# Key stage tile by tile, and inputs loaded with the first modulation blocks, in a two-block network on one core

### Which function is being tuned?

```python
def first_block(x, c, ctx, c_ctx, ada_w, ada_b, norm_mix, w_in, ...):
    for l in range(DEPTH):
        m_lat = jnp.split((jax.nn.silu(c) @ ada_w[l] + ada_b[l])[:, None, :], 6, axis=-1)
        m_ctx = jnp.split(jax.nn.silu(c_ctx) @ ada_w[l] + ada_b[l], 6, axis=-1)
        h = modulate(rmsnorm(x, norm_mix[l]), m_lat[0], m_lat[1])
        hc = modulate(rmsnorm(ctx, norm_mix[l]), m_ctx[0], m_ctx[1])
        f, p, q, k, v, gates = split_proj(h @ w_in[l])
        ...                                   # attention, Fourier and pooling branches, merge
        h2 = modulate(rmsnorm(x, norm_ffn[l]), m_lat[3], m_lat[4])
        x = x + m_lat[5] * peer(h2, peer_wq[l], peer_keys[l], peer_u[l], peer_v[l])
        ...                                   # in layer 0 the same for ctx

def peer(h, wq, sub_keys, u_tab, v_tab):      # for each of 128 tokens at a time:
    q = (xc @ wq).reshape(C, 8, 2, 128)
    s = jnp.einsum('chpd,hpnd->chpn', q, sub_keys)
    s1, i1 = lax.top_k(s[:, :, 0], 16)
    s2, i2 = lax.top_k(s[:, :, 1], 16)
    ...                                       # the best 16 of the 256 sums per head: eidx, top
    g = jax.nn.softmax(top, axis=-1)
    a = jax.nn.gelu(jnp.einsum('chkd,cd->chk', u_tab[eidx], xc))
    return jnp.einsum('chk,chkd->cd', g * a, v_tab[eidx])
```

### What does the change do?

At the start, the two tiles of x, the small vectors and the two tiles of ctx are issued in the setup stage, which squares, scales and transposes x; the fourth modulation block gets a place of its own in `proj`, so that all four load at once; the 26 small transfers and the 1.8 MB of tables move from `ada_stage` to the head of the projection stage. In the unhosted key stages each item is one tile of one head side, in the order block 0 and 1 for tile 0, block 0 for tile 1, blocks 2 and 3 for tile 0, then the rest of tile 1; the fourth query block takes the first one's slot; the last indices of tile 0 are worked out inside the stage and `last_picks` goes. Ahead of the experts stage 9 rows are gathered in layer 0 and 12 in layer 1, as before: 3 or 5 at once, 4 more when the fourth query block is used up, the others at the stage's last product, in another order of slots; before, 4 or 6 were gathered within the stage and the others beside `last_picks`. Two pairs of modulation blocks move from the key stage to `attend` and `norm`, and those in the projection stand later. The transposes that turn rows back are put among the key items. The core of the diff:

```diff
     plan_ada()
+    beside_ring[len(plan) - 1] = (RING, proj[:, 0:SLOT], None, False)
     for _ in range(2):
...
             slot = beside_ring[n_load][0]
+            if plan[n_load][0][0] == "ada":
+                turn = (turn + 1) % RING
         else:
-            skips = plan[n_load][0] == ("conv", 0, 0) or plan[n_load][0][0] == "wq" and plan[n_load][0][2] == 3
+            skips = plan[n_load][0] == ("conv", 0, 0)
             turn = (turn + (2 if skips and n_load not in guest_loads else 1)) \
                 % (2 if n_load in guest_loads else RING)
...
             sp.dma_start(common, io["common"]).then_inc(*packs_loaded.one(16))
+            for t in range(2):
+                sp.dma_start(stream[:, t, :], io["x"][0, t * P:t * P + P, :]).then_inc(*latents_loaded.one(16))
...
+            for t in range(2):
+                sp.dma_start(stream[:, 2 + t, :], io["ctx"][0, t * P:t * P + P, :]).then_inc(*loaded.one(16))
             issue_loads(sp)
...
                     pe.transpose(psum[:, a, 0:rows], row_packs[0:rows, a, :], ident[0:rows, 0:rows]).then_inc(*products.one())
+                turn_raw(pe, 0)
...
                 dve.memset(soft, 0.0).then_inc(*step_v.one())
+                scale_pair(dve, 0)
                 vector(dve)
...
-                act.wait_ge(*step_v.at(7))
+                squares(act, latents_loaded, 0)
+                squares(act, loaded, 1)
+                act.wait_ge(*columns_known[0])
...
-    def load_inputs(sp):
-
-        for t in range(2):
-            sp.dma_start(stream[:, t, :], io["x"][0, t * P:t * P + P, :]).then_inc(*loaded.one(16))
-            sp.dma_start(stream[:, 2 + t, :], io["ctx"][0, t * P:t * P + P, :]).then_inc(*loaded.one(16))
-
...
     def load_beside(sp):
-        load_inputs(sp)
-        small_queue.append(small_loads(sp))
-        sp.wait_ge(*loaded.now())
-        issue_loads(sp, islice(small_queue[0], 8), 3)
-        more_of_small(sp)
-
-    def more_of_small(sp):
-        for _ in islice(small_queue[0], 6):
+        issue_loads(sp)
+
+    def await_small(sp):
+        for _ in small_loads(sp):
             pass
-
-    def rest_of_small(sp):
-        for _ in small_queue[0]:
-            pass
-
-    def await_small(sp):
-        rest_of_small(sp)
         issue_loads(sp)
         sp.wait_ge(*small_loaded.now())
...
+    def squares(act, arrived, s):
+        act.wait_ge(*arrived.now())
+        for t in (2 * s, 2 * s + 1):
+            act.activation(mixed_v[:, t, :], stream[:, t, :], ACT.Square,
+                           accum_out=stats[:, t:t + 1]).then_inc(*gated.one())
+
+    def scale_pair(dve, s):
+        t0 = 2 * s
+        if s == 0:
+            dve.wait_ge(*gated.at(2))
+        inverse_root(dve, stats[:, 16 + t0:18 + t0], stats[:, t0:t0 + 2], stats[:, 32:38], DM)
+        for t in (t0, t0 + 1):
+            dve.tensor_scalar(mixed_v[:, t, :], stream[:, t, :], stats[:, 16 + t:17 + t], None,
+                              ALU.mult).then_inc(*scaled.one())
...
             for b in range(4):
-                if b == 3:
-                    turn_raw(pe, 0)
+                if b == 2:
...
-            for s in range(2):
-                scale_pair(dve, s)
-            for g in range(0, 8, 2):
+            for g in (0, 2):
                 dst, src = raw_part(g)
-                dve.wait_ge(*filled.at(g + 1))
+                dve.tensor_copy(dst, src).then_inc(*read_v.one())
+            scale_pair(dve, 1)
+            for g in (4, 6):
+                dst, src = raw_part(g)
+                dve.wait_ge(*filled.at(g - 3))
                 dve.tensor_copy(dst, src).then_inc(*read_v.one())
             dve.wait_ge(*products.at(5))
...
-            dve.wait_ge(*read_v.at(2))
-            dve.wait_ge(*read_a.at(2))
-            for k in range(KD):
-                x = turned_s[0][:, k, :]
-                dve.tensor_scalar(x, x, first_gain(0, k, 0), first_shift(0, k, 0), ALU.mult, ALU.add).then_inc(*step_v.one())
+            dve.wait_ge(*read_v.at(4))
+            dve.wait_ge(*read_a.at(4))
+            for s, k in [(0, k) for k in range(KD)] + [(1, k) for k in range(2)]:
+                x = turned_s[s][:, k, :]
+                dve.tensor_scalar(x, x, first_gain(0, k, s), first_shift(0, k, s), ALU.mult, ALU.add).then_inc(*step_v.one())
...
+    TILE_FIRST = ((0, 0), (1, 0), (0, 1), (2, 0), (3, 0), (3, 1), (1, 1), (2, 1))
+    BLOCK_FIRST = ((0, 0), (1, 0), (2, 0), (3, 0), (3, 1))
...
-        split = (3,)
-        items = [(4 * b + j, t, n) for b in range(4) for t, n in (((0, 1), (1, 1)) if b in split else ((0, 2),)) for j in range(4)]
+        order = BLOCK_FIRST if hosted() else TILE_FIRST
+        items = [(4 * b + j, t, 1 if (b, 1) in order else 2) for b, t in order for j in range(4)]
+        first_item = [4 * [b_ for b_, _ in order].index(b) for b in range(4)]
+        last_item = [4 * max(i for i, (b_, _) in enumerate(order) if b_ == b) + 3 for b in range(4)]
...
+            n0, freed = len(used) + 1, {}
+            assert [plan[n0 + b][0] for b in range(4)] == [("wq", l, b) for b in range(4)]
...
-                if h % 4 == 0 and t0 == 0:
-                    w = take(pe, ("wq", l, h // 4))
+                w = slot_view(n0 + h // 4)
+                if i == first_item[h // 4]:
+                    pe.wait_ge(*landing[n0 + h // 4])
...
-                if h % 4 == 3 and t0 + nt == 2:
-                    release()
+                if i == last_item[h // 4]:
+                    freed[h // 4] = products.now()
                 if i >= 1:
                     dot(pe, i - 1)
+                if i in rows_at:
+                    turn_row_back(pe, rows_at.index(i))
             dot(pe, last)
-            turn_rows_back(pe)
+            used.extend(freed[b] for b in range(4))
             if l == 1:
                 turn_memory(pe)
...
             dve.wait_ge(*step_v.now())
+            if not hosted():
+                pair_indices(dve, 2 * s, PEER_HEADS - 2)
+                dve.wait_ge(*step_v.now())
+                write_picks(dve, l, 2 * s, 2 * TOPK, PICKS)
...
-    def last_picks(l, t):
-
-
-        open_stage()
-
-        def vector(dve):
-            pair_indices(dve, t, PEER_HEADS - 2)
-            dve.wait_ge(*step_v.now())
-            write_picks(dve, l, t, 2 * TOPK, PICKS)
-
-        run_stage(vector=vector)
...
-    slot_no = ([r % ROWS for r in range(MORE_FROM)] + [(ROWS + r) % MORE_ROWS for r in range(THIRD - MORE_FROM)]
+    first_order = [6, 7, 8, 0, 1, 2, 3, 4, 5, 9]
+    late_order = [6, 7, 8, 11, 12, 0, 1, 2, 3, 4, 5, 10, 9]
+    slot_no = ([first_order[r % ROWS] for r in range(MORE_FROM)] + [(ROWS + r) % MORE_ROWS for r in range(THIRD - MORE_FROM)]
                + [late_order[r % MORE_ROWS] for r in range(4 * PICKS)])
     landing_no = [slot_no[:r + 1].count(u) for r, u in enumerate(slot_no)]
...
-    def rows_beside_keys(pool, wq0, rows):
+    def rows_beside_keys(pool, wq3, after_lent, after_products, rows):
+
 
         pool.wait_ge(*picked_first.now())
-        pool.wait_ge(*used[wq0])
         for row in range(rows):
-            issue_row(pool, rows_used.total + row, 0, 0, row)
-        begun[0] = rows
-
-    def rows_beside_picks(pool, keys_done, rows):
-
-        pool.wait_ge(*keys_done)
-        for row in range(begun[0], rows):
+            if row == after_lent:
+                pool.wait_ge(*used[wq3])
+            if row == after_products:
+                pool.wait_ge(*products.now())
             issue_row(pool, rows_used.total + row, 0, 0, row)
         begun[0] = rows
...
-        quads.host(project_, (1, 3, 5, 7))
+        quads.host(project_, (2, 5, 8, 11))
         quads.host(branch, (0,))
         quads.host(merge, (1, 5, 9, 13, 17))
         quads.host(turn)
-        quads.host(attend, (4, 18))
+        quads.host(attend, (4, 11, 18))
         quads.host(merge_late, (1, 3))
         turn, out_, norm, keys = to_keys(0, 0, True)
         quads.host(turn, (0,))
         quads.host(out_, (1, 3))
-        quads.host(norm, (0,))
-        wq0 = len(used) + 1
-        quads.host(keys, (3, 8), then_rows=lambda pool: rows_beside_keys(pool, wq0, 4))
-        keys_done = products.now()
-        quads.host(lambda: last_picks(0, 0), then_rows=lambda pool: rows_beside_picks(pool, keys_done, 9))
+        quads.host(norm, (0, 0))
+        wq3 = len(used) + 4
+        quads.host(keys, then_rows=lambda pool: rows_beside_keys(pool, wq3, 3, 7, 9))
...
-        wq0_ = len(used) + 1
-        quads.host(keys, then_rows=lambda pool: rows_beside_keys(pool, wq0_, 6))
-        keys_done_ = products.now()
-        quads.host(lambda: last_picks(1, 0), then_rows=lambda pool: rows_beside_picks(pool, keys_done_, 12))
+        wq3_ = len(used) + 4
```

More of the change, by code:

```diff
@@ L10 @@
 from contextlib import ExitStack
-from itertools import accumulate, islice
+from itertools import accumulate
 import numpy as np
@@ L148, in build_kernel @@
     lent = area("lent", SLOT)
-    row_packs = mixed[:, 0:384].rearrange("p (a b) -> p a b", a=3)
```

(88 more changed lines are left out.)

### What did one profiled run look like?

The page is one execution under the profiler, slowest core; times in us unless marked ns, Lnnn a source line. Parts: engine busy times, 40 slices in busy tenths (PEclk is TensorE's granted clock), DMA queues, the critical chain, the costliest instruction groups (busy, mean ns, idle before and its releaser), DMA issues. The chain is left out here.

```text
span 3567.3 us, 30576 instructions
## 1 busy us (share of the span) xinstructions
PE 2666.3 (75%) x8773; PEld 1343.5 (38%) x8773; DVE 2342.4 (66%) x5334; ACT 705.1 (20%) x1885; POOL 1483.5 (42%) x1582
## 2 busy tenths in 40 slices
PE   6998667876798667863287877098418899999998
PEld 3444633223462232211022463042102365565555
DVE  1232887988887778889855467977895546424642
ACT  1021100322123200310132220022003214311331
POOL 0000265775546665767773026667677400000000
PEclk8999888996899888996698988599659999999999
DMA  8657599999999999999998259999999853334322
GB/s 316 247 172 260 213 396 392 406 392 336 395 398 365 371 404 403 409 389 367 409 409 305 83 195 404 409 392 409 407 410 409 313 189 134 118 107 145 133 95 77
DMA packets 345649, 1086.52 MB, mean 305 GB/s; under 512 B 32656, under 2 KB 41356, under 8 KB 338188
## 3 DMA queue, kind: packets, MB, share of 16 engines
q0 software_dynamic: 227216, 849.45, 60.9%
q1 hardware_dynamic: 118268, 235.12, 18.7%
HBM read 1080.21 MB, written 4.24 MB: 304 GB/s over the span
## 5 line engine op out<-in xcount | busy, mean ns | idle before, releaser
L2447 ACT ACTIVATE heads<-common,dots 128x128 f32<-128x128 f32 x768 | 289.2, 398 | 627.5 <-PE psum L2463 490.1
L2503 POOL DMA_INDIRECT lent<-in_peer_u_dram,picks_u x274 | 258.3, 943 | 342.9 <-DVE picks_u L2199 172.0
L2413 DVE SCALAR_TENSOR_TENSOR lent<-lent,psum 128x1024 f32<-128x1024 f32 x274 | 326.3, 1218 | 40.0 <-DMA lent<-in_peer_u_dram,picks_u 35.1
L1214 PE MATMUL psum<-ring,turned 128*128 128x512 f32 (+1 forms) x800 | 327.5, 569 | 24.4 <-DMA ring<-in_w_out_dram 6.4
L2463 PE MATMUL psum<-lent,heads 128*128 128x512 f32 x524 | 283.3, 634 | 41.9 <-DMA lent<-in_peer_v_dram,picks_u 29.4
L2463 PE MATMUL psum<-proj,heads 128*128 128x512 f32 x374 | 206.9, 647 | 136.6 <-ACT heads L2447 113.3
L2503 POOL DMA_INDIRECT lent<-in_peer_v_dram,picks_u x262 | 254.1, 970 | 104.4 <-issue 38.3
L1884 PE MATMUL psum<-ring,turned 128*128 128x512 f32 x512 | 238.6, 625 | 43.4 <-DVE mixed L1938 21.7
L2421 DVE SCALAR_TENSOR_TENSOR psum<-lent,dots,psum 128x512 f32<-128x512 f32 x262 | 197.7, 755 | 93.1 <-DMA lent<-in_peer_v_dram,picks_u 83.0
L2463 PE MATMUL psum<-turned,heads 128*128 128x512 f32 x258 | 143.8, 646 | 153.3 <-ACT heads L2447 131.0
L2413 DVE SCALAR_TENSOR_TENSOR proj<-proj,psum 128x1024 f32<-128x1024 f32 x195 | 233.8, 1219 | 30.7 <-DMA proj<-in_peer_u_dram,picks_u 24.5
(11 more groups left out here) (416 smaller groups left out, 4686.3 us busy)
## 6 DMA issues: line engine op xcount, KB each, us to landing
ring<-in_w_in_dram SPq DMA_DIRECT2D x37, 2048.0 KB, 9.1
ring<-in_peer_wq_dram SPq DMA_DIRECT2D x10, 2048.0 KB, 14.6
lent<-in_w_in_dram SPq DMA_DIRECT2D x9, 2048.0 KB, 7.9
ring<-in_w_out_dram SPq DMA_DIRECT2D x9, 2048.0 KB, 7.9
proj<-in_ada_w_dram POOLq DMA_DIRECT2D x14, 1024.0 KB, 6.4
heads<-in_ada_w_dram POOLq DMA_DIRECT2D x13, 1024.0 KB, 7.1
gate_rows<-in_ada_w_dram POOLq DMA_DIRECT2D x13, 1024.0 KB, 7.0
lent<-in_w_out_dram SPq DMA_DIRECT2D x5, 2048.0 KB, 8.1
```

The lines of the kernel that those rows point to most:

```text
L1214: mm = pe.matmul(psum[:, b % nb, 0:cols], lhs(k, it), w[:, kk, :], start=k == 0, stop=k == k_total - 1)
L2413: dve.scalar_tensor_tensor(out=src, in0=src, scalar=1.0, in1=kept_row, op0=ALU.mult, op1=ALU.mult, accum_out=weight).then_inc(rows_used.se ...
L2447: act.activation(diags[n % DIAGS], ident, ACT.Copy, scale=dots[:, j:j + 1]).then_inc(diag_ready.sem, 1)
L2503: pool.indirect_dma_start(out=row_slot(r), out_offset=None, in_=tables_dram[which], in_offset=bass.IndirectOffsetOnAxis(ap=picks_u[:, t, j ...
```

### How long did it take before?

| what | value |
|---|---|
| time, median of 3 (lowest to highest) | 3570.54 us (3567.91 to 3576.24) |
| profiled execution: its time, its span | 3569.07 us, 3567.3 us |
| busy share of the span: PE, DVE, ACT, POOL | 75%, 66%, 20%, 42% |
| mean granted clock of TensorE, share of full | 0.886 |
| 0 to 50 us: PE busy; DMA share, GB/s | 18.44 us; 0.93, 351 |
| 50 to 335 us: PE busy; DMA share, GB/s | 267.21 us; 0.67, 238 |
| 335 to 420 us: PE busy, DVE busy; DMA share, GB/s | 71.62 us, 54.33 us; 0.48, 168 |
| 420 to 630 us: DVE busy; DMA share, GB/s | 170.74 us; 1.00, 384 |
| 2050 to 2115 us: PE busy, DVE busy; DMA share, GB/s | 63.51 us, 40.75 us; 0.40, 146 |
| 2160 to 2460 us: DVE busy; DMA share, GB/s | 247.21 us; 1.02, 403 |

### Did it help?

Run time stayed within half a per cent, up by 0.48%.

The changed kernel takes 3586.11 us (median of 8 runs, 3582.52 to 3594.19) against 3569.79 us for the kernel before: ratio 1.0048, 95% interval 1.0037 to 1.0059. It is 0.5% slower. The profiled execution took 3587.66 us, its span 3585.9 us, 18.6 more than before.

What follows compares the result with a forecast made beforehand. The start was taken as bound by arrivals, the stretch behind by TensorE, the gathers after the key stages by DMA. Savings of 11 (start) + 4 (first key stage) + 2 (second) = 17 us gave 3553 us, range 3539 to 3563.

Steps and rivals of the forecast that it cites:

- keeping 4 us of the key stage's 8: First key stage: of 8 us gained, 4 us counted after DMA losses; the moved modulation pairs taken as within that.
- 11 us be saved: Start: inputs issued among the first transfers, inputs and blocks in by about 30 us, first projection matmul 11 us earlier.
- the stage behind keeps TensorE busy: Stretch behind the start: TensorE stays busy there, so the 11 us saved should pass through.
- 32 items of one tile: First key stage: 32 single-tile items take 65 us against 63, so TensorE's work hardly grows.
- the end of the picks within the stage: First key stage: tile 0 done after 41 us instead of 55, so picks end inside and the separate pick stage goes.
- a way to slower: Key stages: fourth-block waits up to 6 us each, weight loads 5 more, start saves only 4: 3588 us; slower 0.05.
- the 8 us of the forecast: First key stage: the experts' first copy moves from 414.11 to about 406.
- gains alike: Second unhosted key stage: gains like the first, of which 2 us were kept.
- The loss to the weight load: After each key stage: a 2 MB load, formerly issued in idle time, joins DMA-saturating gathers, about 5 us per stage.

### Why was the prediction wrong?

The forecast was 17 us faster; it came out 16 us slower. Two costs outweighed the gains, and both are blocks of weights that come too late for TensorE.

**The main cause is the new places of the modulation pairs.** Put into the kernel before with nothing else, they made it 15.6 us slower (3586.5 against 3570.9 us), as much as the whole change. Each pair needs two 1 MB blocks, and three slots hold them. The projection has eight items, so pairs placed at items 8 and 11 both fall behind the last one, next to the following stage's pair, and TensorE waited 7.5 and 1.5 us for blocks whose loads could not be issued earlier; the norm's second pair waited 5.1 us with the norm's transposes behind it. Of what the moved pairs cost in their new places, the prediction said only that keeping 4 us of the key stage's 8 covered it. It priced a pair at its matmuls, 2 us, and never asked whether its blocks would be there.

**The start.** That inputs and blocks would be in by about 30 us and 11 us be saved was right where it was said: the projection began 10.5 us earlier, and its last modulation block was multiplied from 30.26 us. The step that failed is the next, that the stage behind keeps TensorE busy so that the gain passes through. The projection was busy because its pairs were spaced; with the new places it gave back 12.5 us by the merge. Putting the projection's old places back brought 8 us of the total. Even then the first pair waited 4.6 us, because the stage now begins while the DMA still carries tables, small transfers and weights. With the pairs at items 2, 4, 6 and 7, one norm pair moved to the merge and no early rows, the merge started at 106.17 us, 9.1 earlier than before the change, and the kernel took 0.9959 of the time before (0.9945 to 0.9973). So most of the start's gain passes through when the pairs hardly wait, and the whole is then 15 us faster (3558.9 against 3573.9), near the 17 of the forecast.

**The key stages.** That 32 items of one tile cost about as much as the mixed ones held (2.01 us apart), and so did the end of the picks within the stage. The prediction named a way to slower: TensorE would wait for the fourth query block, which reuses the first one's slot, up to 6 us per stage. That wait came, 6.0 us in the second stage and 1.6 in the first. The sum for that way, 3588 us, lies 2 us from the measured time by luck: it has 12 us for waits that took 7.6, and nothing for the moved pairs. The order of the items leaves 8 us of work between asking for the block and needing it, as much as the 8.0 us that the stage's other query blocks take to land. Missing was that the early rows start just then: in the second stage five gathers of 512 KB went out within 5 us around the block's 2 MB, which took 14.1 us to land. With all rows held back until that block was used up it landed in 8.0 us, the waits were gone in both stages, and the time fell by 13 us (10 by the ratios to the kernel before). The Trainium skill says in "DMA: Bandwidth & Descriptors", section "Queues, rings and completion order", that a DMA engine takes turns between the queues that have work for it. The trace agrees with it, since the block, on another queue than the gathers, is slowed while both are under way; other ways of sharing the engines would look the same here.

**The sizes behind.** In the kernel without that wait (the projection's old places, one norm pair moved to the merge, no early rows) the first stage, from the norm's scaling to the experts' copy, took 79.3 us against 87.4 before, the 8 us of the forecast; the second took 82.0 against 84.2, only 2. That the other stage "gains alike" was wrong. It holds no modulation pairs, so the 4 us of two pairs don't leave it. The trace puts the other 2 on transposes that only this stage has at its end (1.97 us): before, they ran beside the last picks, and now the experts' first copy waits for TensorE. The loss to the weight load that joins the saturated gathers was put at 5 us per stage. In that kernel a lead of 7.1 us at the third experts stage's first copy was 3.6 at its end (2826.0 against 2829.6), and one of 7.9 at the first experts stage's copy was 6.1 where its first tile ends, so the loss is nearer 3.5 and 2; that this load is what takes them was not tried by itself.

In sum, by medians: pair places 12 us (8 and 4) and early rows 13 us, 25 lost, against 10 won, which show once both are undone (3561.0 us against 3570.9). By the ratios it is 14, 10 and 7. No run tried the new start or the new order of the key items by itself, so how the gain divides between them rests on the traces.

### What carries over to other kernels?

Work that fills gaps on one engine has a supply of its own: before it is moved, count how many loads its slots let run ahead, and keep it spaced by at least the time one of them takes to land. Before an optional early load is started, ask which needed load it will share the DMA with. And check that an index at which work is hung exists in that stage, since what lies past the end piles up there.

### What did the runs show of the hardware?

TensorE's clock was down behind the longer waits for weight blocks, which made the work there dearer: by 1.8 us for the item after a wait of 6.01 us in the second key stage. The granted clock was 1.00 from 76 to 89 us and 0.50, the lower level of 1.2 GHz, from 97 to 107, after the 7.53 us of standing idle; half a modulation pair took 1.94 us there and 1.06 before. Two shorter waits did it too: in the kernel with the projection's pairs put back, a half pair after 2.80 us of waiting ran at 1.00, and the next one, after another 1.79, at 0.50. In the second key stage it was 1.00 before the 6.01 us wait and 0.50 from 2100 to 2104 after it (the windows view after: us, busy time and count of PE, PEld, DVE, ACT, POOL, granted clock, DMA share, GB/s).

```profile
76.00:89.00 13.00, 13.00 (x76) 9.71 (x72) 0.42 (x1) 0.77 (x2) 1.05 (x2) 1.00 0.48 169
97.00:107.00 10.00, 7.08 (x29) 1.66 (x30) 0.00 (x0) 0.58 (x1) 1.05 (x2) 0.50 0.79 304
...
2085.00:2094.00 9.00, 9.00 (x83) 9.00 (x82) 8.55 (x43) 1.95 (x8) 2.81 (x3) 1.00 0.94 336
2100.00:2104.00 4.00, 3.69 (x17) 3.69 (x18) 0.00 (x0) 0.00 (x0) 0.00 (x0) 0.50 0.02 4
```

The Trainium skill's page "TensorE: Matmul & The Clock Gate" (Part 1) calls the slow clock the default state, which activity releases; the fall to 0.50 behind the waits agrees with it.
